# TensorE's moving tiles set 32 bytes past the weights' place, modulo 256 bytes

## The chip, the core and the metric

The kernel runs on one core of a Trainium2 chip. Its measure is device microseconds of one execution; several executions are timed and the median is given. Of the core's engines, TensorE multiplies (here "PE", and "PEld" for its weight loads), VectorE ("DVE") and ScalarE ("ACT") work element by element, GpSimd ("POOL") does a little, and SyncE ("SP") issues the transfers. SBUF is the on-chip memory that all operands of TensorE are read from: 128 partitions, and in each a tile is a run of bytes. PSUM holds the products.

## What is computed

Two blocks of a language model, one after the other, on 256 tokens of width 1024, in float32. The first has two layers of: MLP, a mixer of three kinds of attention, MLP. The second has one layer: a scan and a short convolution ("hybrid"), then 16 experts. MLP hidden width is 2816 (D_FF), an expert's 512; 16 learned tokens are put ahead of the 256 in the second block.

```python
def swiglu(x, wg, wu, wd):
    return (jax.nn.silu(x @ wg) * (x @ wu)) @ wd

def first_block(x, ...):
    for l in range(DEPTH):                       # 2 layers
        x = x + 0.5 * swiglu(rmsnorm(x, ffn1_norm[l]), ffn1_wg[l], ffn1_wu[l], ffn1_wd[l])
        h = rmsnorm(x, mix_norm[l]) @ w_in[l]
...
def second_block(x, ...):
    for l in range(DEPTH_2):                     # 1 layer
        u = rmsnorm_2(h, norm_mix[l])
        proj = u @ w_in[l]
...
        h = h + jnp.concatenate([y_ssd, y_sc], axis=-1) @ w_out[l]
        u2 = rmsnorm_2(h, norm_ffn[l])
        h = h + hier_moe(u2, ...)
...
    for e in range(N_EXPERTS):                   # in hier_moe, 16 experts
        h = jax.nn.silu(t @ w_gate[e]) * (t @ w_up[e])
        out = out + combine[:, e:e + 1] * (h @ w_down[e])
```

## The kernel before

**Products in three parts.** TensorE works on float32r operands. To keep float32 accuracy each operand is split in a high part (ScalarE, `split_high`) and a low part, the rest (VectorE, `split_low`), and each product is three matmuls, written by `mm3`: high x high, high weights x low activations, low weights x high activations. Each of the three has its own weight load of 128 columns; the activations stream past, 256 columns in most places.

**Weight units.** Weights come from memory in units of 1 MB, 2,048 float32 columns (8,192 bytes) in each partition, through three raw slots, three high and three low ones (`unit_raw`, `unit_high`, `unit_low`), eight raw and four split ones among the experts (`raw_x`, `high_x`, `low_x`). Semaphores order load, split, use and reuse; nothing plans the order but the program text, and each engine works its own list off from top to bottom.

**An MLP.** Eleven steps (STEPS), each with a gate unit, an up unit and a down unit. In `mlp_pe`, `projection` does 16 x 3 matmuls with the eight 128-row tiles of the normed activations, `down` another 16 x 3 with the 256 hidden features of that step, HH and HL. So a step is 96 projection matmuls and 48 down ones. The activations are the pair UH/UL in the first MLP of a layer and U2H/U2L in the second. The last step's hidden features are in HH_LAST/HL_LAST.

**Where else UH and UL are used.** As the moving operand of the mixer's input projection (`opening_unit`, `half_unit`) and output projection, and of the hybrid's output projection, there beside YH/YL. As the stationary operand, with the weights streaming, in the token units of the mixer's and hybrid's projections and in the experts: there `projection` (line 2677) holds UH[:, k, 0:P] or UL and streams 512 columns of a unit, and `down` (line 2698) does so with HH/HL.

**Places in SBUF.** Tiles that `sb(...)` makes are laid one behind the other in the order of the calls, each at a multiple of 32 bytes. The units come first, then X, TMP, UH, UL and so on. UH, UL, HH and HL have rows of TT = 272 columns of 4 bytes although most uses read 256 of them: UH[:, k, SEQ] starts at column META = 16 of row k. Behind all of these starts the arena, where `own(...)` puts the tiles of three stages over one another: "one" for the first block (PROJ, ROT; U2H, U2L, HH_LAST and HL_LAST lie over those), "two" for the hybrid (UNH, UNL, YH, YL, XS, ...), "moe" for the experts (XTK, YTH, the fourth split slots `unit_high3` and `unit_low3` over YH and YL, raw slots 3 to 7). Weight tiles inside a unit start at multiples of 512 bytes from its start.

Of the kernel before, what the change touches and what calls it, by code (L numbers as in the profile page):

```python
# [17 lines left out]
F32 = mybir.dt.float32  # L18
F32R = mybir.dt.float32r
# [14 lines left out]
NEG = -1e30  # L34
UNIT = 2048


# [112 lines left out]
def build(nc, a, out):  # L150

    ctx = ExitStack()
    with ctx:
# [5 lines left out]


        raw = [sb(f"unit_raw{i}", [P, UNIT]) for i in range(3)]
        high = [sb(f"unit_high{i}", [P, UNIT], F32R) for i in range(3)]
        low = [sb(f"unit_low{i}", [P, UNIT], F32R) for i in range(3)]
        X = sb("X", [P, KT, TT])
        TMP = sb("TMP", [P, KT, TT])
        UH = sb("UH", [P, KT, TT], F32R)
        UL = sb("UL", [P, KT, TT], F32R)
        STD = sb("STD", [P, TT])
        RSTD = sb("RSTD", [P, TT])
        SG = sb("SG", [P, 2, TT])  # L170
        H = sb("H", [P, 2, TT])
        HH = sb("HH", [P, 2, TT], F32R)
        HL = sb("HL", [P, 2, TT], F32R)
        K = sb("K", [P, K_COLS])
# [19 lines left out]
        one_b = sb("one_b", [P, P], BF16)  # L194
        arena = nc.sbuf_base if not callable(nc.sbuf_base) else nc.sbuf_base()
        psum = ctx.enter_context(nc.psum_tensor("psum", [P, 8, 512], F32))

# [71 lines left out]
        YH = own("two", "YH", [P, KT, T], F32R)  # L269
        YL = own("two", "YL", [P, KT, T], F32R)  # L270
        XS_AT = parts["two"]
        XS = own("two", "XS", [P, 16, TT])
# [53 lines left out]
        assert parts["moe"] <= YH_AT  # L326
        parts["moe"] = YH_AT
        high_x = high + [own("moe", "unit_high3", [P, UNIT], F32R)]
# [87 lines left out]

        U1 = UH[:, :, SEQ], UL[:, :, SEQ]
        U2 = U2H[:, :, :], U2L[:, :, :]
# [426 lines left out]
        def mixer_pe(pe, l, g, i):  # L845
            def opening_unit():
                unit_ready(pe, g, C1)
                for k in range(KT):
                    if k % 2 == 0:
                        pe.wait_ge(u_low, 4 * i + (k // 2 + 1))  # L850
                    for m in range(2):
                        w = slice(k * 256 + m * P, k * 256 + m * P + P)
                        mm = mm3(pe, psum[:, PROJ_BANK[0], m * T:(m + 1) * T], high[C1 % 3][:, w], low[C1 % 3][:, w],
                                 UH[:, k, SEQ], UL[:, k, SEQ], start=(m == 0 and k == 0), stop=(k == KT - 1))
                mm.then_inc(unit_used, 1)

            def half_unit(j, m):
                s = (C1 + j) % 3
                if j in TOKEN_UNITS:
                    t = slice(META + m * P, META + m * P + P)  # L860
                    for k in range(KT):
                        w = slice(k * 256, k * 256 + 256)
                        mm = mm3(pe, psum[:, PROJ_BANK[j], m * 256:m * 256 + 256], UH[:, k, t], UL[:, k, t],
                                 high[s][:, w], low[s][:, w], start=(m == 0 and k == 0), stop=(k == KT - 1))
                    return mm
                for k in range(KT):
                    w = slice(k * 256 + m * P, k * 256 + m * P + P)
                    mm = mm3(pe, psum[:, PROJ_BANK[j], m * T:(m + 1) * T], high[s][:, w], low[s][:, w],
                             UH[:, k, SEQ], UL[:, k, SEQ], start=(m == 0 and k == 0), stop=(k == KT - 1))
                return mm  # L870
# [83 lines left out]
            def out_part(k, ds_):  # L954

                u, m = OUT_OF[k]
                s = (C2 + u) % 3
                for d in ds_:
                    w = slice(m * D + d * P, m * D + d * P + P)
                    mm = mm3(pe, psum[:, d // 2, (d % 2) * T:(d % 2 + 1) * T], high[s][:, w], low[s][:, w],  # L960
                             UH[:, k, SEQ], UL[:, k, SEQ], start=(k == 0 and d % 2 == 0), stop=True)
                    if k == 5 and d % 2 and d < KT - 1:
                        mm.then_inc(PM.sem, PM.inc(f"x{d // 2}"))
                if ds_[-1] == KT - 1 and m == len(OUT_TILES[u]) - 1:
                    mm.then_inc(unit_used, 1)
# [159 lines left out]
        def mixer_act(act, l, g):  # L1125
# [30 lines left out]
            def feature_high(k):  # L1156
                act.wait_ge(PM.sem, PM.at(f"ot{k}", l))
                act.activation(UH[:, k, SEQ], psum[:, O_BANK, T:2 * T], ACT.Copy).then_inc(AM.sem, AM.inc(f"high{k}"))

            def out_high(mark, ready, k0, n, bank):  # L1160
                act.wait_ge(PM.sem, PM.at(ready, l))
                act.activation(UH[:, k0:k0 + n, SEQ], psum[:, bank, 0:n * T].rearrange("p (k t) -> p k t", k=n), ACT.Copy)\
                   .then_inc(AM.sem, AM.inc(mark))
# [113 lines left out]
        def mixer_dve(dve, l, g, i):  # L1277
# [78 lines left out]
            def feature_low(k):  # L1356
                dve.wait_ge(AM.sem, AM.at(f"high{k}", l))
                dve.tensor_tensor(UL[:, k, SEQ], psum[:, O_BANK, T:2 * T], UH[:, k, SEQ].bitcast(F32), ALU.subtract)\
                   .then_inc(DM.sem, DM.inc(f"low{k}"))

            def out_low(mark, ready, k0, n, bank):
                dve.wait_ge(AM.sem, AM.at(ready, l))
                dve.tensor_tensor(UL[:, k0:k0 + n, SEQ], psum[:, bank, 0:n * T].rearrange("p (k t) -> p k t", k=n),
                                  UH[:, k0:k0 + n, SEQ].bitcast(F32), ALU.subtract).then_inc(DM.sem, DM.inc(mark))

# [264 lines left out]
        def hybrid_pe(pe):  # L1630

            def z_unit(c):
# [3 lines left out]
                for i in range(8):  # L1636
                    n, kk = (i % 2, i // 2) if half == 0 else (i // 4, i % 4)
                    t = slice(META + n * P, META + n * P + P)
                    k = 4 * u + kk
# [222 lines left out]
            for u in range(8):  # L1862
# [10 lines left out]
                for d in range(KT):  # L1873
                    for a_ in range(2):
                        k = 2 * r + a_
                        xh, xl = (UH[:, k, SEQ], UL[:, k, SEQ]) if k < 8 else (YH[:, k - 8, :], YL[:, k - 8, :])
                        w = slice(a_ * D + d * P, a_ * D + d * P + P)
# [23 lines left out]
        def hybrid_act(act):  # L1901
# [88 lines left out]
            def y_high(n):  # L1990
                act.wait_ge(QM.sem, QM.at(f"f{n}"))
                c0, w = CHUNKS[n]
                for b in range(2):
                    ins = act.activation(UH[:, 4 * b:4 * b + 4, c0:c0 + w],
                                         psum[:, FEAT_B[b], :].rearrange("p (k t) -> p k t", k=4), ACT.Copy)
                ins.then_inc(BM.sem, BM.inc(f"uhy{n}"))
# [90 lines left out]
        def hybrid_dve(dve):  # L2087
# [96 lines left out]
            def y_low_of(n):  # L2184
                dve.wait_ge(BM.sem, BM.at(f"uhy{n}"))
                c0, w = CHUNKS[n]
                for b in range(2):
                    ins = dve.tensor_tensor(UL[:, 4 * b:4 * b + 4, c0:c0 + w], psum[:, FEAT_B[b], :].rearrange("p (k t) -> p k t", k=4),
                                            UH[:, 4 * b:4 * b + 4, c0:c0 + w].bitcast(F32), ALU.subtract)
                ins.then_inc(EM.sem, EM.inc(f"uly{n}"))  # L2190
# [929 lines left out]
```

## Time and profile before

| | us |
|---|---|
| median of 3 runs (1619.39 to 1624.73) | 1619.48 |
| the profiled execution | 1619.51 |
| its span, first to last instruction | 1617.7 |
| TensorE busy | 1573.6 |
| VectorE busy | 1139.4 |
| ScalarE busy | 862.4 |

A matmul's bar in the timeline is its whole latency, so bars of successive matmuls overlap; the distance from one start to the next is what a matmul takes of TensorE's time. In a timeline row the first number is the start and the second the length, both in us; then engine, line, operation, output <- moving operand, stationary operand, and shapes.

### The profile page before, as it was taken

How to read it: one execution, taken by the hardware profiler on the slowest of the kernel's cores; microseconds unless marked ns; L12 is line 12 of the kernel's file. 1: busy time of each engine (PE TensorE's matmuls, PEld its weight loads, DVE VectorE, ACT ScalarE, POOL GpSimd, SP SyncE). 2: the span in 40 equal slices, each digit the busy share in tenths (PEclk: the TensorE clock that was granted, in tenths of full speed). 3: DMA queues.
4: the chain of work that ended last, by engine and by line, in shares of the span. 5: the costliest groups of instructions: out<-in, count | busy, mean ns of one | idle time of the engine just before them, and what ended most of it. 6: DMA issues, size and time to landing. Idle time of an engine off the chain costs nothing.

```text
span 1617.7 us, 30373 instructions
## 1 busy us (share of the span) xinstructions
PE 1573.6 (97%) x11886; PEld 1477.5 (91%) x11886; DVE 1139.4 (70%) x1416; ACT 862.4 (53%) x1066; POOL 63.4 (4%) x53
## 2 busy tenths in 40 slices
PE   7999999999999999999999999999999989999998
PEld 6999998889999999998888999989999978888886
DVE  7655587776555665558767655568688678889887
ACT  5434455664443643345566444476544467667665
POOL 0000020000000000002100000010310000000000
PEclk9999999999999999999999999999999999999999
DMA  8666744136565576674314555645533659898992
GB/s 281 199 196 186 183 141 121 48 117 210 185 197 182 179 221 194 186 182 130 110 54 144 195 187 186 193 141 183 157 106 130 245 198 362 314 362 314 349 336 107
DMA packets 243793, 311.76 MB, mean 193 GB/s; under 512 B 51940, under 2 KB 183588, under 8 KB 243700
## 3 DMA queue, kind: packets, MB, share of 16 engines
q1 hardware_dynamic: 243088, 309.57, 59.5%
q8 instruction: 57, 0.93, 0.2%
q10 hardware_dynamic: 612, 0.96, 0.2%
q14 instruction: 36, 0.29, 0.1%
HBM read 306.97 MB, written 1.05 MB: 190 GB/s over the span
## 4 chain that ended last, share of the span: by engine, by line
PE 87%; DVE 6%; ACT 3%; DVEq 2%; issue 2%; DMA 0%; ACTq 0%; SPq 0%
PE psum L409 20%; PE psum L411 20%; PE psum L410 20%; PE psum L2687 3%; PE psum L2688 3%; PE psum L2689 3%; DVE unit_low L401 2%; PE psum L2713 2%; PE psum L2714 2%; PE psum L2715 2%; ACT unit_high L395 1%; PE psum L908 1%; PE psum L2633 1%; PE psum L917 1%; PE psum L892 1%
## 5 line engine op out<-in xcount | busy, mean ns | idle before, releaser
L401 DVE TENSOR_TENSOR unit_low<-unit_raw,unit_high 128x2048 fp32r<-128x2048 f32 (+1 forms) x186 | 426.2, 2293 | 208.3 <-ACT unit_high L395 208.1
L395 ACT ACTIVATE unit_high<-unit_raw 128x2048 fp32r<-128x2048 f32 (+1 forms) x186 | 347.3, 1871 | 131.8 <-PE psum L411 131.8
L409 PE MATMUL psum<-UH,unit_high 128*128 128x256 f32 x1120 | 318.5, 284 | 7.6 <-DVE UL L455 3.6
L410 PE MATMUL psum<-UL,unit_high 128*128 128x256 f32 x1120 | 315.4, 282 | 0.0
L411 PE MATMUL psum<-UH,unit_low 128*128 128x256 f32 x1120 | 315.2, 281 | 0.0
L2424 DVE TENSOR_TENSOR unit_low<-unit_raw,unit_high 128x2048 fp32r<-128x2048 f32 x96 | 215.4, 2285 | 20.8 <-ACT unit_high L2420 20.7
L409 PEld LDWEIGHTS psum<-UH,unit_high 128*128 128x128 f32 x1120 | 212.4, 190 | 10.7 <-DVE UL L455 3.9
L411 PEld LDWEIGHTS psum<-UH,unit_low 128*128 128x128 f32 x1120 | 212.5, 190 | 0.0
L410 PEld LDWEIGHTS psum<-UL,unit_high 128*128 128x128 f32 x1120 | 211.6, 189 | 0.1
L409 PE MATMUL psum<-U2H,unit_high 128*128 128x256 f32 x704 | 197.2, 280 | 2.3 <-DVE U2L L455 1.5
L410 PE MATMUL psum<-U2L,unit_high 128*128 128x256 f32 x704 | 196.4, 279 | 0.0
L411 PE MATMUL psum<-U2H,unit_low 128*128 128x256 f32 x704 | 196.3, 279 | 0.0
L2420 ACT ACTIVATE unit_high<-unit_raw 128x2048 fp32r<-128x2048 f32 x96 | 178.8, 1918 | 21.1 <-PE psum L411 9.1
L410 PE MATMUL psum<-HL,unit_high 128*128 128x256 f32 x640 | 179.4, 280 | 0.0
L411 PE MATMUL psum<-HH,unit_low 128*128 128x256 f32 x640 | 179.3, 280 | 0.0
L409 PE MATMUL psum<-HH,unit_high 128*128 128x256 f32 x640 | 178.9, 280 | 0.0
L409 PEld LDWEIGHTS psum<-U2H,unit_high 128*128 128x128 f32 x704 | 132.4, 188 | 3.1 <-DVE U2L L455 1.9
L410 PEld LDWEIGHTS psum<-U2L,unit_high 128*128 128x128 f32 x704 | 132.3, 188 | 0.1
L411 PEld LDWEIGHTS psum<-U2H,unit_low 128*128 128x128 f32 x704 | 132.3, 188 | 0.0
L409 PEld LDWEIGHTS psum<-HH,unit_high 128*128 128x128 f32 x640 | 121.1, 189 | 0.0
L410 PEld LDWEIGHTS psum<-HL,unit_high 128*128 128x128 f32 x640 | 120.4, 188 | 0.0
L411 PEld LDWEIGHTS psum<-HH,unit_low 128*128 128x128 f32 x640 | 120.3, 188 | 0.0
(498 smaller groups left out, 2940.4 us busy)
## 6 DMA issues: line engine op xcount, KB each, us to landing
unit_raw<-in_ffn_wg SPq DMA_DIRECT2D x44, 1024.0 KB
unit_raw<-in_ffn_wu SPq DMA_DIRECT2D x44, 1024.0 KB
unit_raw<-in_ffn_wd SPq DMA_DIRECT2D x44, 1024.0 KB
unit_raw<-in_w_in SPq DMA_DIRECT2D x32, 1024.0 KB
unit_raw<-in_expert_w_gate SPq DMA_DIRECT2D x32, 1024.0 KB, 6.9
unit_raw<-in_expert_w_up SPq DMA_DIRECT2D x32, 1024.0 KB, 7.8
unit_raw<-in_expert_w_down SPq DMA_DIRECT2D x32, 1024.0 KB, 6.3
unit_raw<-in_w_out SPq DMA_DIRECT2D x10, 1024.0 KB
```

Source lines behind the costliest of these rows:

```text
L395: act.activation(high[s][:, 0:w], raw[s][:, 0:w], ACT.Copy).then_inc(unit_high, 1)
L401: dve.tensor_tensor(low[s][:, 0:w], raw[s][:, 0:w], high[s][:, 0:w].bitcast(F32), ALU.subtract).then_inc(unit_low, 1)
L409: pe.matmul(dst, wh, xh, start=start, stop=False, skip_group_check=True)
L410: pe.matmul(dst, wh, xl, start=False, stop=False, skip_group_check=True)
L411: return pe.matmul(dst, wl, xh, start=False, stop=stop, skip_group_check=True)
L2420: act.activation(high_x[e % SPLITS][:, :], raw_x[(e + 3) % RAWS][:, :], ACT.Copy).then_inc(unit_high, 1)
L2424: dve.tensor_tensor(low_x[e % SPLITS][:, :], raw_x[(e + 3) % RAWS][:, :], high_x[e % SPLITS][:, :].bitcast(F32), ALU.subtract).then_inc(un ...
L2687: pe.matmul(psum[:, bank, :], UH[:, k, 0:P], high_x[s][:, w], start=(k == 0), stop=False)
L2688: pe.matmul(psum[:, bank, :], UL[:, k, 0:P], high_x[s][:, w], start=False, stop=False)
L2689: mm = pe.matmul(psum[:, bank, :], UH[:, k, 0:P], low_x[s][:, w], start=False, stop=(k == KT - 1))
L2713: pe.matmul(dst, hh[:, m, :], high_x[s][:, w], start=first, stop=False, skip_group_check=True)
L2714: pe.matmul(dst, hl[:, m, :], high_x[s][:, w], start=False, stop=False, skip_group_check=True)
```

## The change

- UH, UL, HH and HL lose their 16 unused columns: rows of 256 columns, 1,024 bytes. All uses with `SEQ` read the whole row instead. In the hybrid's output stage (`y_high`, `y_low_of`) and the token units, column numbers fall by META.
- A filler tile `phase` of 32 bytes (PHASE) stands ahead of UH, and HH and HL come right behind UL, so that all four start 32 bytes past a unit's start, modulo 256 (LINE).
- The arena's start is rounded up so that it too stands 32 bytes past, which it did before as well; in "two" XS and what follows it, and in "moe" the fourth split slots, start 32 bytes further on than by the old rule. With that raw slots 3 to 7 move as well.
- The tiles between (STD, RSTD, SG, H, K and the small ones) shift with their neighbours.

No instruction is added or removed, none changes its place in an engine's list, and shapes stay, except that HH, HL and one UH/UL step of VectorE and ScalarE are now one run of 512 columns instead of two of 256.

```diff
@@ -33,6 +33,9 @@
 EPS = 1e-6
 NEG = -1e30
 UNIT = 2048
+
+
+LINE, PHASE = 256, 32
 STEPS = FF // 256
...
@@ -158,19 +161,21 @@
             return ctx.enter_context(nc.semaphore(name))
+        UNITS_AT = ((nc.sbuf_base if not callable(nc.sbuf_base) else nc.sbuf_base()) + 31) // 32 * 32
         raw = [sb(f"unit_raw{i}", [P, UNIT]) for i in range(3)]
         high = [sb(f"unit_high{i}", [P, UNIT], F32R) for i in range(3)]
         low = [sb(f"unit_low{i}", [P, UNIT], F32R) for i in range(3)]
         X = sb("X", [P, KT, TT])
         TMP = sb("TMP", [P, KT, TT])
-        UH = sb("UH", [P, KT, TT], F32R)
-        UL = sb("UL", [P, KT, TT], F32R)
+        phase = sb("phase", [P, PHASE // 4])
+        UH = sb("UH", [P, KT, T], F32R)
+        UL = sb("UL", [P, KT, T], F32R)
+        HH = sb("HH", [P, 2, T], F32R)
+        HL = sb("HL", [P, 2, T], F32R)
         STD = sb("STD", [P, TT])
         RSTD = sb("RSTD", [P, TT])
         SG = sb("SG", [P, 2, TT])
         H = sb("H", [P, 2, TT])
-        HH = sb("HH", [P, 2, TT], F32R)
-        HL = sb("HL", [P, 2, TT], F32R)
         K = sb("K", [P, K_COLS])
         GC = sb("GC", [P, 96])
         CW = sb("CW", [P, 104])
...
@@ -193,6 +198,7 @@
         tri_b = sb("tri_b", [P, P], BF16)
         one_b = sb("one_b", [P, P], BF16)
         arena = nc.sbuf_base if not callable(nc.sbuf_base) else nc.sbuf_base()
+        arena += (UNITS_AT + PHASE - arena) % LINE
         psum = ctx.enter_context(nc.psum_tensor("psum", [P, 8, 512], F32))
...
@@ -268,6 +274,7 @@
         YH_AT = parts["two"]
         YH = own("two", "YH", [P, KT, T], F32R)
         YL = own("two", "YL", [P, KT, T], F32R)
+        parts["two"] += PHASE
         XS_AT = parts["two"]
         XS = own("two", "XS", [P, 16, TT])
         RAW_AT = parts["two"]
...
@@ -324,7 +331,7 @@
         YTH = own("moe", "YTH", [P, D], F32R)
         YTL = own("moe", "YTL", [P, D], F32R)
         assert parts["moe"] <= YH_AT
-        parts["moe"] = YH_AT
+        parts["moe"] = YH_AT + PHASE
         high_x = high + [own("moe", "unit_high3", [P, UNIT], F32R)]
         low_x = low + [own("moe", "unit_low3", [P, UNIT], F32R)]
         assert parts["moe"] <= XS_AT
...
@@ -414,7 +421,7 @@
         CASTS = ((id_b, K_ID), (tri_b, K_TRI), (one_b, K_ONE), (maskT_b, K_MASKT))
-        U1 = UH[:, :, SEQ], UL[:, :, SEQ]
+        U1 = UH[:, :, :], UL[:, :, :]
         U2 = U2H[:, :, :], U2L[:, :, :]
         def late_fold(dve, i):
...
@@ -958,7 +965,7 @@
                 for d in ds_:
                     w = slice(m * D + d * P, m * D + d * P + P)
                     mm = mm3(pe, psum[:, d // 2, (d % 2) * T:(d % 2 + 1) * T], high[s][:, w], low[s][:, w],
-                             UH[:, k, SEQ], UL[:, k, SEQ], start=(k == 0 and d % 2 == 0), stop=True)
+                             UH[:, k, :], UL[:, k, :], start=(k == 0 and d % 2 == 0), stop=True)
                     if k == 5 and d % 2 and d < KT - 1:
                         mm.then_inc(PM.sem, PM.inc(f"x{d // 2}"))
                 if ds_[-1] == KT - 1 and m == len(OUT_TILES[u]) - 1:
...
@@ -1155,11 +1162,11 @@
             def feature_high(k):
                 act.wait_ge(PM.sem, PM.at(f"ot{k}", l))
-                act.activation(UH[:, k, SEQ], psum[:, O_BANK, T:2 * T], ACT.Copy).then_inc(AM.sem, AM.inc(f"high{k}"))
+                act.activation(UH[:, k, :], psum[:, O_BANK, T:2 * T], ACT.Copy).then_inc(AM.sem, AM.inc(f"high{k}"))
             def out_high(mark, ready, k0, n, bank):
                 act.wait_ge(PM.sem, PM.at(ready, l))
-                act.activation(UH[:, k0:k0 + n, SEQ], psum[:, bank, 0:n * T].rearrange("p (k t) -> p k t", k=n), ACT.Copy)\
+                act.activation(UH[:, k0:k0 + n, :], psum[:, bank, 0:n * T].rearrange("p (k t) -> p k t", k=n), ACT.Copy)\
                    .then_inc(AM.sem, AM.inc(mark))
             high_of(3)
...
@@ -1355,13 +1362,13 @@
             def feature_low(k):
                 dve.wait_ge(AM.sem, AM.at(f"high{k}", l))
-                dve.tensor_tensor(UL[:, k, SEQ], psum[:, O_BANK, T:2 * T], UH[:, k, SEQ].bitcast(F32), ALU.subtract)\
+                dve.tensor_tensor(UL[:, k, :], psum[:, O_BANK, T:2 * T], UH[:, k, :].bitcast(F32), ALU.subtract)\
                    .then_inc(DM.sem, DM.inc(f"low{k}"))
             def out_low(mark, ready, k0, n, bank):
                 dve.wait_ge(AM.sem, AM.at(ready, l))
-                dve.tensor_tensor(UL[:, k0:k0 + n, SEQ], psum[:, bank, 0:n * T].rearrange("p (k t) -> p k t", k=n),
-                                  UH[:, k0:k0 + n, SEQ].bitcast(F32), ALU.subtract).then_inc(DM.sem, DM.inc(mark))
+                dve.tensor_tensor(UL[:, k0:k0 + n, :], psum[:, bank, 0:n * T].rearrange("p (k t) -> p k t", k=n),
+                                  UH[:, k0:k0 + n, :].bitcast(F32), ALU.subtract).then_inc(DM.sem, DM.inc(mark))
             projected(0)
             low_of(3)
...
@@ -1989,9 +1996,9 @@
             def y_high(n):
                 act.wait_ge(QM.sem, QM.at(f"f{n}"))
-                c0, w = CHUNKS[n]
+                t = slice((n - 1) * P, n * P)
                 for b in range(2):
-                    ins = act.activation(UH[:, 4 * b:4 * b + 4, c0:c0 + w],
+                    ins = act.activation(UH[:, 4 * b:4 * b + 4, t],
                                          psum[:, FEAT_B[b], :].rearrange("p (k t) -> p k t", k=4), ACT.Copy)
                 ins.then_inc(BM.sem, BM.inc(f"uhy{n}"))
...
@@ -2183,10 +2190,10 @@
             def y_low_of(n):
                 dve.wait_ge(BM.sem, BM.at(f"uhy{n}"))
-                c0, w = CHUNKS[n]
+                t = slice((n - 1) * P, n * P)
                 for b in range(2):
-                    ins = dve.tensor_tensor(UL[:, 4 * b:4 * b + 4, c0:c0 + w], psum[:, FEAT_B[b], :].rearrange("p (k t) -> p k t", k=4),
-                                            UH[:, 4 * b:4 * b + 4, c0:c0 + w].bitcast(F32), ALU.subtract)
+                    ins = dve.tensor_tensor(UL[:, 4 * b:4 * b + 4, t], psum[:, FEAT_B[b], :].rearrange("p (k t) -> p k t", k=4),
+                                            UH[:, 4 * b:4 * b + 4, t].bitcast(F32), ALU.subtract)
                 ins.then_inc(EM.sem, EM.inc(f"uly{n}"))
             def short_norm(j):
...
```

In the other places (lines 851 to 873, 1635, 1873) the same replacement is made: SEQ by the whole row, or META taken from a column number.

## Rows read from the trace of the kernel before

**Rows 1.** The page: engines (busy us, share, instructions), TensorE's clock in 40 slices
```profile
PE 1573.6 (97%) x11886; PEld 1477.5 (91%) x11886; DVE 1139.4 (70%) x1416; ACT 862.4 (53%) x1066; POOL 63.4 (4%) x53
...
PEclk9999999999999999999999999999999999999999
```

**Rows 2.** Windows: length, busy PE, PEld, DVE, ACT, POOL; clock, DMA share, GB/s
```profile
46.00:205.00 159.00, 159.00 (x1353) 159.00 (x1352) 93.57 (x82) 66.72 (x54) 0.00 (x0) 1.00 0.69 199
205.00:350.00 145.00, 138.96 (x1148) 125.06 (x1146) 107.62 (x269) 82.95 (x196) 15.19 (x8) 1.00 0.35 104
...
1400.50:1475.10 74.60, 74.60 (x349) 60.94 (x348) 65.80 (x51) 51.73 (x43) 0.00 (x0) 1.00 0.93 332
```

**Rows 3.** The page: the chain that ended last, by engine
```profile
PE 87%; DVE 6%; ACT 3%; DVEq 2%; issue 2%; DMA 0%; ACTq 0%; SPq 0%
```

**Rows 4.** TensorE's waits (us, times, longest), 205 to 350, then 1325 to 1600
```profile
PE psum L917 <- ACT QCOS L1140: 3.0, 5, 1.1
...
PE psum L2687 <- DVE unit_low L2424: 1.1, 1, 1.1
```

**Rows 5.** Timeline (start us, length), first MLP of layer one, TensorE
```profile
46.78 0.28 PE L409 MATMUL psum<-UH,unit_high 128*128 128x256 f32 x1
...
58.13 0.28 PE L409 MATMUL psum<-HH,unit_high 128*128 128x256 f32 x1
...
63.73 0.28 PE L409 MATMUL psum<-UH,unit_high 128*128 128x256 f32 x1
...
182.41 0.28 PE L409 MATMUL psum<-UH,unit_high 128*128 128x256 f32 x1
```

**Rows 6.** Timeline, second MLP of layer one, TensorE
```profile
379.94 0.28 PE L409 MATMUL psum<-U2H,unit_high 128*128 128x256 f32 x1
...
391.14 0.28 PE L409 MATMUL psum<-HH,unit_high 128*128 128x256 f32 x1
...
396.80 0.28 PE L409 MATMUL psum<-U2H,unit_high 128*128 128x256 f32 x1
...
514.82 0.28 PE L409 MATMUL psum<-U2H,unit_high 128*128 128x256 f32 x1
```

**Rows 7.** Timeline, HH_LAST's unit and YH's, TensorE
```profile
1053.70 0.28 PE L409 MATMUL psum<-HH_LAST,unit_high 128*128 128x256 f32 x1
...
1059.31 0.39 PE L1644 MATMUL psum<-unit_high,UH 128*128 128x512 f32 x1
...
1254.07 0.28 PE L410 MATMUL psum<-YL,unit_high 128*128 128x256 f32 x1
...
1265.05 0.28 PE L411 MATMUL psum<-YH,unit_low 128*128 128x256 f32 x1
```

**Rows 8.** Groups by line (busy us, mean ns of one, idle before)
```profile
L409 PE MATMUL psum<-UH,unit_high 128*128 128x256 f32 x1120 | 318.5, 284 | 7.6 <-DVE UL L455 3.6 <-issue 2.6 <-DVE PROJ L1286 0.9
```

**Rows 9.** Timeline, first projection of the mixer, TensorE
```profile
205.01 0.28 PE L409 MATMUL psum<-UH,unit_high 128*128 128x256 f32 x1
...
213.47 0.59 PE L432 MATMUL psum<-TMP,K 128*128 128x256 f32 x2
```

**Rows 10.** Timeline, experts, TensorE
```profile
1387.31 0.40 PE L2688 MATMUL psum<-unit_high,UL 128*128 128x512 f32 x1
...
1398.22 0.39 PE L2726 MATMUL psum<-RT,SEL 128*128 128x4 f32 x3
...
1409.32 0.39 PE L2687 MATMUL psum<-unit_high,UH 128*128 128x512 f32 x1
...
1412.12 0.39 PE L2713 MATMUL psum<-unit_high,HH 128*128 128x512 f32 x1
...
1417.71 0.39 PE L2687 MATMUL psum<-unit_high,UH 128*128 128x512 f32 x1
...
1487.20 0.40 PE L2715 MATMUL psum<-unit_low,HH 128*128 128x512 f32 x1
1487.44 0.40 PE L2713 MATMUL psum<-unit_high,HH 128*128 128x512 f32 x1
```

More of the change, by code:

```diff
@@ L853, in opening_unit @@
                         mm = mm3(pe, psum[:, PROJ_BANK[0], m * T:(m + 1) * T], high[C1 % 3][:, w], low[C1 % 3][:, w],
-                                 UH[:, k, SEQ], UL[:, k, SEQ], start=(m == 0 and k == 0), stop=(k == KT - 1))
+                                 UH[:, k, :], UL[:, k, :], start=(m == 0 and k == 0), stop=(k == KT - 1))
                 mm.then_inc(unit_used, 1)
@@ L859, in half_unit @@
                 if j in TOKEN_UNITS:
-                    t = slice(META + m * P, META + m * P + P)
+                    t = slice(m * P, m * P + P)
                     for k in range(KT):
@@ L868, in half_unit @@
                     mm = mm3(pe, psum[:, PROJ_BANK[j], m * T:(m + 1) * T], high[s][:, w], low[s][:, w],
-                             UH[:, k, SEQ], UL[:, k, SEQ], start=(m == 0 and k == 0), stop=(k == KT - 1))
+                             UH[:, k, :], UL[:, k, :], start=(m == 0 and k == 0), stop=(k == KT - 1))
                 return mm
@@ L1637, in z_unit @@
                     n, kk = (i % 2, i // 2) if half == 0 else (i // 4, i % 4)
-                    t = slice(META + n * P, META + n * P + P)
+                    t = slice(n * P, n * P + P)
                     k = 4 * u + kk
@@ L1875, in hybrid_pe @@
                         k = 2 * r + a_
-                        xh, xl = (UH[:, k, SEQ], UL[:, k, SEQ]) if k < 8 else (YH[:, k - 8, :], YL[:, k - 8, :])
+                        xh, xl = (UH[:, k, :], UL[:, k, :]) if k < 8 else (YH[:, k - 8, :], YL[:, k - 8, :])
                         w = slice(a_ * D + d * P, a_ * D + d * P + P)
```

## The prediction

> **What bounds the kernel.** First the page's engine rows: TensorE 97% busy, VectorE 70%, ScalarE 53%, the granted clock at nine tenths or more in every slice [rows 1], 1.00 in the windows of the steady stages [rows 2], which is the 2.4 GHz level; the chain that ended last is 87% PE [rows 3]. A reader should see one engine and no cold clock. Then TensorE's waits by stage: busy for 159.00 of 159 us between 46 and 205 [rows 2]; busy for 138.96 of 145 in the first mixer (205 to 350) [rows 2], where the longest wait, for ScalarE's QCOS, sums to 3.0; and one wait of 1.1 us in the experts (1325 to 1600) [rows 4]. So nearly every nanosecond between two matmul starts is on the path, and what matters is not how long a matmul is drawn (0.28 us, its latency) but the pitch from one start to the next. The timeline gives it: count matmuls between two rows, divide.
>
> I call phase the distance of a tile's start from the weight units' start, modulo 256 bytes. From the sizes: raw, high and low units are whole multiples of 256, so phase 0; X and TMP hold 8,704 bytes = 34 x 256. UH and UL thus stand at 0, but column 16 is 64 bytes in and a row of 272 columns is 4 x 256 + 64, so UH[:, k, SEQ] stands at 64(k+1): 64, 128, 192, 0 and again. HH is at 128 and 192, HL at 0 and 64. The arena starts at 32, with 1,024-byte rows in U2H, HH_LAST, YH: 32 for all. Weight columns are always at 0.
>
> **Pitch before.** The same step of 96 projection and 48 down matmuls, all 128x256 against 128x128 weights, runs in two places with other moving tiles:
> - First MLP: eight steps 46.78 to 182.41, 16.95 us each. The 96 with UH/UL take 46.78 to 58.13, 118.2 ns each; the 48 with HH/HL 58.13 to 63.73, 116.7 ns [rows 5].
> - Second MLP: eight steps 379.94 to 514.82, 16.86 us each. With U2H/U2L 379.94 to 391.14, 116.7 ns; HH/HL 391.14 to 396.80, 117.9 ns [rows 6].
> - HH_LAST behind U2 (every moving tile at 32): 1053.70 to 1059.31, 48 in 5.61, 116.9; YH/YL, also at 32: 1254.07 to 1265.05, 94 in 10.98, 116.8 [rows 7].
>
> Same shape, same weights' place, same engine; only the moving address differs. Constant phase 32 gives 116.7 each time, the row stride of 64 costs 1.5 to 1.6 ns. HH loses 1.2 ns or nothing at the same address, depending on what ran before it: the offset between weight load and stream seems to be carried over. With UH, HH and HH_LAST all at 32 no such change is left, so I take 116.7 for all. That is also 280 periods of 2.4 GHz for 256 columns, and the floor of every 256-column row here.
>
> **The change part by part.** No instruction is added, removed or moved; tiles move.
>
> 1. UH/UL in MLP one of each layer: a step falls from 16.95 to 144 x 116.67 = 16.80, 0.154 us. Eleven steps, two layers: 22 x 0.154 = **-3.4 us**.
> 2. HH/HL in MLP two of each layer: 16.86 to 16.80, 0.06 us, ten steps twice: **-1.2 us**.
> 3. UH in mixer projection, output projection and the hybrid's output: 1,120 triples with UH [rows 8] less 704 in MLPs (2 x 22 units x 16) leave 416 x 3 = 1,248 matmuls. Their first 72: 205.01 to 213.47, 117.5 ns [rows 9], 0.8 above 116.67: 1.0 us. TensorE waits about 6 of 145 us there [rows 2], so I count **-0.9**.
> 4. Experts, where roles are turned: UH or HH is stationary, 512 weight columns stream. Before, UH is at 64k (no column offset) and the stream at 0, or 32 in the fourth slot; afterwards stationary 32 against stream 0, or 64 in the fourth slot. This pair, 32 behind, is shown by no long stretch. The nearest rows: a stretch of gate and up matmuls through all four slots, 1387.31 to 1398.22, 47 in 10.91, 232.1 ns; and a unit in the fourth slot alone, the only one offset by 32, 1409.32 to 1412.12, 12 in 2.80, 233.3 [rows 10]. I take 233.3 for all afterwards, since it is twice 116.7, the number of the pairs at constant 32: 768 x 1.2 = +0.9. The 360 down matmuls with HH (24 from 1412.12 to 1417.71, 232.9 each) give 0.14. **+1.0 us**. Ends: -1.0 (goes the other way by as much) to +3.7 (1,128 matmuls of 232.4 ns slower by 1.4%, UH's loss).
> 5. Token units (192 matmuls with UH stationary): no more than 1.6 ns either way, 0.3 us; none taken.
> 6. VectorE and ScalarE write HH, HL and UH at new places. No row gives an address a price on them: I take none. In the MLP they are busy 93.57 and 66.72 of 159 us, so a cover of 40% lies over them; in the experts VectorE's 65.80 of 74.60 us would have to grow by 13% [rows 2].
> 7. Raw slots 3 to 7 go from 32 to 64; DMA is busy 0.93 of an expert pass [rows 2], the thinnest cover here. TensorE waits for a unit 1.1 us in 275 [rows 4], so transfers would have to slow by several per cent to show. None taken.
>
> Sum: -3.4 - 1.2 - 0.9 + 1.0 = -4.5. The profiled execution took 1619.51 us (span 1617.7 and 1.8 around it), 0.03 above the median; 1619.5 - 4.5 = **1615.0 us**.
>
> **A rule against it.** The two MLPs show 118.2 and 116.7 ns for one shape at two addresses [rows 5, 6]. The Trainium skill, "TensorE: Matmul & The Clock Gate", Part 2, section "Step-by-step: what each phase is for", says that the streamed operand and the weight load have independent read ports and that loading the next weights takes no bandwidth from the running matmul; "SBUF — State Buffer", section "SBUF: two separate sides", names the port pair shared by VectorE and GpSimd as the only contention between engines. By that rule an address cannot matter and the sum would be 0; the trace disagrees by 1.5 ns a matmul.
>
> **Rivals.**
> - No effect: addresses do nothing, and the difference between the MLPs comes of something else that stays, or of a part of the address that the change leaves (tile distance beyond 256 bytes, say: the arena stands an odd number of 256-byte lines past the units, UH afterwards an even one, and all my rows at 32 are in the arena). Against: UH's rows cover both kinds of line. Price: parts 1 to 3 vanish, experts +-1: 1618.5 to 1620.5. Chance 0.08.
> - The experts pay nothing or gain (their pitch follows UH now being constant, as the MLPs' does): -5.5 to -6.5, 1613 to 1614. Chance 0.12.
> - The experts pay UH's 1.4%: +3.7, net -1.8, 1617.7. Chance 0.08.
> - Slower: stationary 32 bytes behind is a bad pair, each of 1,128 matmuls at 240 ns, the longest among the experts' starts within a unit (1487.20 to 1487.44) [rows 10], 7.6 over their mean: +8.6, net +3.1, 1622.6. It decides from 4.9 ns a matmul on. For it: no row has this pair over many matmuls. Against: a unit offset by 32 the other way runs at 233.3, and no stretch of one layout [rows 5 to 10] stands over 1.4% above the best. Chance 0.03.
> - Much faster: 280 periods for 256 columns is itself a phase cost, and a tile at 32 from a common line gets rid of it: 7 ns on some 5,000 matmuls, -35 us. Against: U2, HH_LAST and YH are at 32 already and run at 116.7. Chance 0.02.
>
> **How the numbers follow.** Forecast 0.67 for 1614 to 1616.5 around 1615.0. Its neighbours (experts free, experts dear) reach 1613 and 1617.7; I take 1612.8 to 1618.2, which leaves out the slower and the much faster case and most of the no-effect case, about 0.12. A measurement of this kernel tells 0.5% (8.1 us) from no change; -4.5 us is 0.28%, the whole gain without the experts' loss 0.34%. Same therefore holds forecast, both expert cases, no effect and most of the slower case, 0.95; faster by more than 8.1 us needs a lower floor, 0.04 with the unknown; slower by as much, 0.01.
>
> **What would show it.** Afterwards: a step of the first MLP at 16.80 us, equal to the second's 16.80; UH/UL and HH/HL stretches at 116.7 in both; eight steps of either at 134.4 us. In the experts, the same 47-matmul stretch at 10.97 instead of 10.91, and the four passes together 1 us longer. VectorE's and ScalarE's splits unchanged, TensorE's waits too. I am wrong in the cause if MLP one stays at 16.95, wrong in the size if the floor is not 116.7 for UH outside the arena, and wrong in sign only if the experts' matmuls rise by 5 ns.

## The result, and the profile after

| | before | after |
|---|---|---|
| median, us (lowest to highest of 18; one of before, 1726.12, is an outlier) | 1621.95 (1619.11 to 1625.37) | 1618.89 (1616.32 to 1621.06) |
| ratio of the two, with its 95% interval | | 0.9978 (0.9971 to 0.9986) |
| the profiled execution | 1619.51 | 1620.87 |
| its span | 1617.7 | 1619.1 |
| its mean granted clock | 0.997 | 0.989 |

The kernel became faster by 0.22%, 3.6 us by the ratio (2.3 to 4.7). The forecast of -4.5 is a ratio of 0.9972 and lies in the interval; 1618.89 lies 0.7 us above the range that was given, 1612.8 to 1618.2. The two profiled executions alone would say the opposite, +1.4 us. Both facts have to be accounted for, and the pitch of the matmuls (the time from one start to the next) comes first.

The page after: engines, granted clock, and the chain that ended last by engine:

```profile
PE 1574.9 (97%) x11886; PEld 1478.1 (91%) x11886; DVE 1139.6 (70%) x1416; ACT 862.7 (53%) x1066; POOL 63.4 (4%) x53
...
PEclk9999999999999999999999999999999989999999
...
PE 85%; DVE 7%; ACT 3%; DVEq 2%; issue 1%; DMA 1%; SPq 0%; ACTq 0%
```

Counts of instructions and the busy time of VectorE and ScalarE stand within 0.3 us of [rows 1]; TensorE is drawn busier, and one slice of the clock shows an 8 (it will turn out not to be where the time went). No group of the page says what changed. The timeline of the changed kernel does, at the same matmuls as [rows 5] (first MLP) and [rows 6] (second MLP):

```profile
47.39 0.28 PE L416 MATMUL psum<-UH,unit_high 128*128 128x256 f32 x1
...
58.59 0.28 PE L416 MATMUL psum<-HH,unit_high 128*128 128x256 f32 x1
...
64.19 0.28 PE L416 MATMUL psum<-UH,unit_high 128*128 128x256 f32 x1
...
181.79 0.28 PE L416 MATMUL psum<-UH,unit_high 128*128 128x256 f32 x1
...
381.02 0.28 PE L416 MATMUL psum<-U2H,unit_high 128*128 128x256 f32 x1
...
392.23 0.28 PE L416 MATMUL psum<-HH,unit_high 128*128 128x256 f32 x1
...
397.82 0.28 PE L416 MATMUL psum<-U2H,unit_high 128*128 128x256 f32 x1
...
515.42 0.28 PE L416 MATMUL psum<-U2H,unit_high 128*128 128x256 f32 x1
```

The 96 projection matmuls now take 11.20 us in the first MLP (11.35 before), the 48 with HH 5.60 or 5.59 in both (5.66 before in the second), and eight steps 134.40 us in both: 16.80 us a step, 116.67 ns a matmul. The mixer's first projection and the experts, against [rows 9] and [rows 10]:

```profile
204.19 0.28 PE L416 MATMUL psum<-UH,unit_high 128*128 128x256 f32 x1
...
212.59 0.38 PE L439 MATMUL psum<-TMP,K 128*128 128x256 f32 x1
...
1388.07 0.40 PE L2695 MATMUL psum<-unit_high,UL 128*128 128x512 f32 x1
...
1399.04 0.28 PE L2733 MATMUL psum<-RT,SEL 128*128 128x4 f32 x2
```

The projection's 72 take 8.40 us (8.46 before), the experts' 47 gate and up matmuls 10.97 (10.91 before).

**Where the profiled execution lost it again.** Both kernels have 11,886 matmuls in the same order, so the start of the n-th can be subtracted from the start of the n-th. After minus before moves in two ways:

| stretch (us of before) | change in it | what runs |
|---|---|---|
| up to 40 | +0.6 | start |
| 40 to 205, 548 to 736 | -3.1 | first MLPs |
| 357 to 521, 889 to 1053 | -1.2 | second MLPs |
| 205 to 357, 736 to 889, 1053 to 1290, jumps left out | -0.6 | mixers and hybrid |
| 1290 to 1590 | +0.6 | experts |
| 280 to 305, 521 to 548, 788 to 812 | +2.2, +1.3, +1.5 | three jumps |

Without the start and the jumps that is -4.3 us; with them +1.3, which is the profiled difference to 0.1. Windows at the jumps, first of the kernel before, then after (length, busy PE, PEld, DVE, ACT, POOL with counts; clock, DMA share, GB/s):

```profile
277.00:285.00 8.00, 6.90 (x59) 6.00 (x59) 5.96 (x23) 4.49 (x16) 0.04 (x1) 1.00 0.29 68
540.00:544.00 4.00, 3.95 (x33) 3.96 (x34) 2.53 (x2) 3.98 (x4) 0.00 (x0) 1.00 0.03 8
803.00:807.00 4.00, 4.00 (x36) 3.83 (x36) 2.29 (x11) 1.56 (x7) 0.00 (x0) 1.00 0.04 8
...
1301.00:1312.00 11.00, 7.09 (x41) 6.78 (x41) 7.41 (x34) 6.79 (x10) 0.00 (x0) 0.69 0.10 31
```

```profile
277.00:285.00 8.00, 7.40 (x40) 6.98 (x39) 4.24 (x18) 3.39 (x14) 0.00 (x0) 0.57 0.28 66
540.00:544.00 4.00, 3.57 (x17) 3.58 (x18) 3.06 (x3) 3.98 (x4) 0.00 (x0) 0.57 0.04 10
803.00:807.00 4.00, 4.00 (x23) 4.00 (x22) 1.56 (x9) 1.26 (x6) 0.00 (x0) 0.57 0.00 0
...
1301.00:1312.00 11.00, 6.78 (x38) 6.52 (x38) 7.09 (x34) 7.01 (x10) 0.00 (x0) 0.53 0.13 33
```

In the first three places TensorE starts 17 to 40 matmuls instead of 33 to 59: the granted clock there is 0.57 instead of 1.00, most of each window being at the 1.2 GHz level. They lie in the mixers and between two layers; TensorE had been busy for 12.00 of the 12 us ahead of the first, 9.99 of the 12 ahead of the second (with a wait of 2.4 us for UL) and 11.88 of the 13 ahead of the third. The fourth pair, 1301 to 1312, is the slice with the 8. The kernel before has a stretch at the lower level there too, at 0.69, though its page shows a 9, and the lag is the same on both sides of it (+0.7 at 1301 and at 1325). In the start, 0 to 40, the granted clock is 1.00 before and 0.91 after, beside the +0.6 of that row. Stretches at 1.2 GHz don't come with the change alone: the trace of the kernel before has none between 40 and 1300, that of the changed kernel at distance 224 (below) none either, and that of the kernel with the old stride shifted by 32 bytes (below) has one at 282.50 to 286.20 (0.54) and one at 545 to 549 (0.57). Nor is the clock of the kernel before the same each time. Of 31 executions of it that ran beside the experiments, the ten at a mean clock of 0.997 took 1618.67 to 1619.72 us, the four at 0.991 took 1624.28 to 1625.15. The kernel after had none above 0.995 in 18. At 0.993 and 0.994, where both have executions, the median of before is 1621.5 (12) and of after 1618.8 (8).

### The profile page after: what moved, and what is told of

Its sections match the earlier page's. It is cut to its first block, busy times and chain, and to the rows that moved or that the text cites. A ratio compares the mean times of both kernels' runs of the same rounds, so it can differ in the third digit from the quotient of the medians.

```text
span 1619.1 us, 30373 instructions
## 1 busy us (share of the span) xinstructions
PE 1574.9 (97%) x11886; PEld 1478.1 (91%) x11886; DVE 1139.6 (70%) x1416; ACT 862.7 (53%) x1066; POOL 63.4 (4%) x53
## 4 chain that ended last, share of the span: by engine, by line
PE 85%; DVE 7%; ACT 3%; DVEq 2%; issue 1%; DMA 1%; SPq 0%; ACTq 0%
PE psum L416 19%; PE psum L417 19%; PE psum L418 19%; PE psum L2694 3%; PE psum L2696 3%; PE psum L2695 3%; DVE unit_low L408 2%; PE psum L2720 2%; PE psum L2722 2%; PE psum L2721 2%; ACT unit_high L402 1%; PE psum L915 1%; PE psum L2640 1%; PE psum L924 1%; PE psum L899 1%
```

## The experiments

"Distance" below is the start of the streamed tile less the start of the weight tile loaded beside it, modulo 256 bytes. The pitch is the mean start-to-start time within one stage of the trace, in ns, stretches at 1.2 GHz left out. The theory: the distance sets the pitch. Its rivals: the row stride of 272 columns costs by itself; or the moving tile's own place counts, and not its distance to the weights.

### Every tile at distance 0, 64 or 224

```diff
-LINE, PHASE = 256, 32
+LINE, PHASE = 256, 0
...
-        phase = sb("phase", [P, PHASE // 4])
+        phase = sb("phase", [P, 64])
```

> The changed kernel with PHASE 0 in place of 32 (the filler is 256 bytes): rows of 1,024 bytes stay, but UH, UL, HH, HL and the whole arena stand at the same place as the weight units modulo 256. If the place matters (32 is a cheap one), the pitch of UH, U2H and HH in the MLPs rises from 116.67 to 118.3 ns or more, and since U2H, YH and UNH are hit too, 8,200 matmuls by 1.6 ns make the kernel some 10 us slower than the changed one, over the kernel before. If it is only the changing phase (the row stride of 64) that costs, the pitch stays at 116.67 and the time that of the changed kernel, 1618.9.

Measured: 1638.37 us (1635.85 to 1639.13), ratio 1.0103 (1.0086 to 1.0119): slower than the kernel before and than the changed one, although its rows are as constant and as short as the changed kernel's. The timeline of this kernel, first MLP and experts:

```profile
48.39 0.28 PE L416 MATMUL psum<-UH,unit_high 128*128 128x256 f32 x1
...
59.91 0.28 PE L416 MATMUL psum<-HH,unit_high 128*128 128x256 f32 x1
...
186.63 0.28 PE L416 MATMUL psum<-UH,unit_high 128*128 128x256 f32 x1
...
1409.82 0.40 PE L2695 MATMUL psum<-unit_high,UL 128*128 128x512 f32 x1
...
1420.54 0.17 PE L2733 MATMUL psum<-RT,SEL 128*128 128x4 f32 x1
```

The 96 take 11.52 us and eight steps 138.24: 120.0 ns. But the experts' 47 take 10.72 instead of 10.97: 228.1 ns instead of 233.4. So a constant row is worth nothing by itself; the value 32 is what counts, and for 512 columns against 128 the order is the other way round.

```diff
-LINE, PHASE = 256, 32
+LINE, PHASE = 256, 64
```

and the same with 224.

> PHASE 64. If only odd multiples of 32 are cheap: pitch 118 or more in all MLPs. If any constant phase is cheap: 116.67.

> PHASE 224, which is 32 bytes behind the weights' place where 32 is ahead of it. If the distance counts without its sign: 116.67 in the MLPs as at 32. If the weight load must come behind the stream: more than 118. In the experts the roles turn, so that stationary is then 32 ahead of the stream: the place theory expects there what the MLPs show at 32.

One execution each: 1626.27 us at 64 and 1625.79 at 224. The pitch is 117.8 in every MLP at 64, 118.3 at 224; gate and up matmuls of the experts 232.4 and 233.2. Every constant distance has a price of its own, and 32 is the best of these four.

### The experts' old rows in the changed kernel

```diff
+        EXP_AT = UNITS_AT + (9 * UNIT + 2 * KT * TT) * 4
+        UHE = nc.alloc_sbuf_tensor_at("UHE", [P, KT, TT], F32R, offset=EXP_AT)
+        ULE = nc.alloc_sbuf_tensor_at("ULE", [P, KT, TT], F32R, offset=EXP_AT + KT * T * 4)
...
-                        pe.matmul(psum[:, bank, :], UH[:, k, 0:P], high_x[s][:, w], start=(k == 0), stop=False)
+                        pe.matmul(psum[:, bank, :], UHE[:, k, 0:P], high_x[s][:, w], start=(k == 0), stop=False)
```

> The changed kernel, but the experts' stationary activations are written to rows of 272 columns again, at 0, 64, 128, 192 from the weights' place (two tiles laid over UH and UL); all else as changed. If the changed stationary place costs the experts 0.6 to 1.0 us, the gate and up pitch falls back from 233.3 to about 232.0, and the kernel is 0.9 us faster than the changed one, 1618.0. If the stationary place does nothing, 233.3 stays.

Measured: 1618.73 us (1616.01 to 1620.46), ratio 0.9985 (0.9975 to 0.9994), not to be told from the changed kernel's 0.9978. The trace tells them apart. Timeline of this kernel, the same 47 matmuls of the experts:

```profile
1386.62 0.39 PE L2698 MATMUL psum<-unit_high,ULE 128*128 128x512 f32 x1
...
1397.52 0.28 PE L2736 MATMUL psum<-RT,SEL 128*128 128x4 f32 x2
```

10.90 us, the 10.91 of before, with 232.0 ns for 233.3, while the MLPs stay at 116.67. (The fourth slot stays where the changed kernel has it, at 64.) The experts' loss is there, comes from UH's new rows, and is under 1 us: too small for the timing.

### The other distances

UH, UL, HH and HL are put at one distance, the arena (U2, HH_LAST, YH) at another:

```diff
+        region = sb("region", [P, 64 + 2 * KT * T + 4 * T])
+        R_AT = UNITS_AT + (9 * UNIT + 2 * KT * TT) * 4 + PHASE_A
+        UH = nc.alloc_sbuf_tensor_at("UH", [P, KT, T], F32R, offset=R_AT)
...
-        arena += (UNITS_AT + PHASE - arena) % LINE
+        arena += (UNITS_AT + PHASE_B - arena) % LINE
```

> UH, UL, HH and HL at 96 and the arena (U2H, U2L, HH_LAST, YH) at 128 from the weights' place, all with rows of 1,024 bytes. So far a constant place gives 120.0 ns at 0, 116.67 at 32, 117.78 at 64 and 118.33 at 224. If the distance sets the pitch by a smooth law, 96 and 128 lie between 116.7 and 118.3. If 116.67 is the floor, neither is below it; if 32 is only the best of the four places tried, one of them may be.

> The same with UH and HH at 160 and the arena at 192. The mean of the four places of the kernel before (64, 128, 192, 0) was 118.27 when each lasts three matmuls; if each place had its own price, 128 and 192 together with 120.0 and 117.78 would have to average to that: (473.1 - 237.8) / 2 = 117.65 each. If a change of place costs by itself, both constant places are cheaper than that.

One execution each: 1640.57 us with 96 and 128, 1619.94 with 160 and 192. UH at 96 runs at 120.0 ns, U2 at 128 (with HH at 96 between) at 118.7, UH at 160 at 120.0, and U2 at 192 at 113.4. Timeline of the second kernel, steps of its first MLP (160) and second MLP (192) in layer one, then its first MLP in layer two:

```profile
47.92 0.28 PE L417 MATMUL psum<-UH,unit_high 128*128 128x256 f32 x1
...
65.20 0.28 PE L417 MATMUL psum<-UH,unit_high 128*128 128x256 f32 x1
...
383.76 0.28 PE L417 MATMUL psum<-U2H,unit_high 128*128 128x256 f32 x1
...
394.65 0.28 PE L417 MATMUL psum<-HH,unit_high 128*128 128x256 f32 x1
...
570.00 0.28 PE L417 MATMUL psum<-UH,unit_high 128*128 128x256 f32 x1
...
587.09 0.28 PE L417 MATMUL psum<-UH,unit_high 128*128 128x256 f32 x1
```

With 192 the 96 take 10.89 us, 113.4 ns: the "floor" of 116.67 is none. At 160 (UH, UL, HH and HL) a step takes 17.28 us in layer one and 17.09 in layer two, with the same tiles and the same code: the distance fixes most of the pitch, not all of it. HH at its 160 shows the same: behind U2 at 192, in the second MLP, its 48 take 394.65 to 400.28, 117.3 ns, where they take 120.0 behind UH at 160 in the first.

### The old stride, shifted by 32 bytes

```diff
+        phase = sb("phase", [P, 8])
         UH = sb("UH", [P, KT, TT], F32R)
...
+        arena += (UNITS_AT + 32 - arena) % 256
```

This is the kernel before with UH's rows at distances 96, 160, 224, 32 and again, instead of 64, 128, 192, 0; the arena is kept at 32.

> The kernel before with one filler of 32 bytes ahead of UH and its rows of 272 columns kept: UH[:, k, SEQ] stands at 96, 160, 224, 32 in turn, HH at 160 and 224, HL at 32 and 96, the arena as before at 32. If the row stride is what costs, the UH pitch stays near 118.3; if the distance of 32 from any multiple of 64 is cheap, it falls to 116.7.

One execution: 1627.71 us. UH's pitch rises from 118.27 to 118.88, U2's stays at 116.7. Most of the lost time is HH's, now at 160, 224, 32 and 96: from 116.7 to 118.6 ns in the first MLPs and from 117.9 to 119.9 in the second, some 960 matmuls each, 3.9 us together, where UH's 0.6 ns on about 3,300 matmuls make 2.0. The plain mean of the constant prices is 118.6 for this mixture (120.0, 119.3 as the mean of both layers, 118.3, 116.7) and 117.5 for before's (117.8, 118.7, 113.4, 120.0); measured 0.3 and 0.8 above. In these two cases UH, with a stride that walks through the distances, pays about their mean, its share of bad ones included, and a bit more.

### UH and UL alone

```diff
-        HH = sb("HH", [P, 2, T], F32R)
-        HL = sb("HL", [P, 2, T], F32R)
...
         H = sb("H", [P, 2, TT])
+        skip = sb("skip", [P, 56])
+        HH = sb("HH", [P, 2, TT], F32R)
+        HL = sb("HL", [P, 2, TT], F32R)
```

> The changed kernel with HH and HL as in the kernel before (rows of 272 columns at 128 and 192, 0 and 64), all else as changed. By the sum of the prediction HH's term is 1.2 us of 4.5: its pitch should return to 117.2 on average, and UH's stay at 116.67. If the phase carries over from HH to UH, UH's pitch rises as well behind each down unit.

One execution: 1621.62 us. Timeline of this kernel, one step of each MLP of layer one:

```profile
47.52 0.28 PE L417 MATMUL psum<-UH,unit_high 128*128 128x256 f32 x1
...
58.72 0.28 PE L417 MATMUL psum<-HH,unit_high 128*128 128x256 f32 x1
...
64.38 0.28 PE L417 MATMUL psum<-UH,unit_high 128*128 128x256 f32 x1
...
392.27 0.28 PE L417 MATMUL psum<-HH,unit_high 128*128 128x256 f32 x1
...
397.93 0.28 PE L417 MATMUL psum<-U2H,unit_high 128*128 128x256 f32 x1
```

UH runs at 116.7 (11.20 us for 96), HH at its old places at 117.9 (5.66 for 48) in both MLPs, where before it took 5.60 in the first. So HH's price at one address depends on what ran ahead of it: behind tiles at constant 32 it pays 1.2 ns, behind the old UH nothing. Moving HH along with UH was needed: left behind, the first MLPs would have lost 0.06 us a step there.

### The weights moved instead

```diff
+        gap = sb("gap", [P, PHASE // 4])
         high = [sb(f"unit_high{i}", [P, UNIT], F32R) for i in range(3)]
         low = [sb(f"unit_low{i}", [P, UNIT], F32R) for i in range(3)]
         X = sb("X", [P, KT, TT])
         TMP = sb("TMP", [P, KT, TT])
-        phase = sb("phase", [P, PHASE // 4])
```

All moving tiles stay where the changed kernel has them; the high and low slots go up by 32, so that the distance is 0 again.

> The changed kernel with the 32-byte filler between the raw and the high slots in place of ahead of UH: UH, UL, HH, HL and the arena stay at 32 from the raw slots, the high and low slots in use by the first block move to 32 as well. If the pitch follows the distance between the streamed tile and the loaded weights, it is now 0 and the MLPs run at 120.0 ns as with PHASE 0 (some 1638 us in all, but the experts at 227.9 in three of four slots); if it follows the tiles' own place, or the raw slots', it stays at 116.67 and 1618.9.

One execution: 1637.09 us. Timeline of this kernel, first MLP and experts:

```profile
47.67 0.28 PE L416 MATMUL psum<-UH,unit_high 128*128 128x256 f32 x1
...
59.19 0.28 PE L416 MATMUL psum<-HH,unit_high 128*128 128x256 f32 x1
...
185.91 0.28 PE L416 MATMUL psum<-UH,unit_high 128*128 128x256 f32 x1
...
1406.91 0.39 PE L2695 MATMUL psum<-unit_high,UL 128*128 128x512 f32 x1
...
1417.68 0.28 PE L2733 MATMUL psum<-RT,SEL 128*128 128x4 f32 x2
```

Eight steps take 138.24 us, to the hundredth what distance 0 took with both at 0. The moving tiles' own places did not change, their pitch went from 116.67 to 120.0. The rival of the moving tile's own place is out for this pair of places: it is the distance. In the experts the fourth slot, in the arena, did not move with the others: three slots are at distance 0 and one is not, and the 47 take 10.77 us, 229.1 ns, between the 228.1 of all four at 0 and the 233.4 of the changed kernel.

### Both best distances at once

Experts on tiles of their own at distance 0 (`UHE`, `ULE`, `HHE`, `HLE`, over the region of UH to HL), the fourth split slots at 0 too, and the MLPs at 32 or at 192:

```diff
-LINE, PHASE = 256, 32
+LINE, PHASE_A, PHASE_B, PHASE_E = 256, 192, 192, 0
...
+        EXP_AT = UNITS_AT + (9 * UNIT + 2 * KT * TT) * 4 + PHASE_E
+        UHE = nc.alloc_sbuf_tensor_at("UHE", [P, KT, T], F32R, offset=EXP_AT)
...
+        HHE = nc.alloc_sbuf_tensor_at("HHE", [P, 2, T], F32R, offset=EXP_AT + 2 * KT * T * 4)
...
-        parts["moe"] = YH_AT + PHASE
+        parts["moe"] = YH_AT + (LINE - PHASE_B) % LINE
```

> The changed kernel with its MLPs at 32, and with the experts' activations and fourth split slot at 0, where the run with PHASE 0 showed 227.9 ns for their matmuls against 233.3. If that pitch belongs to the pair (both operands at one place, 512 columns streaming), 1,128 matmuls gain 5.4 ns each, 6.1 us: some 1612.8 where the changed kernel stands at 1618.9. If it belonged to something else in that kernel (the arena's raw slots, XTK), the experts stay at 233 and the time at 1618.9.

> UH, UL, HH, HL and the arena at 192 from the weights' place (64 bytes behind), the experts' activations and fourth split slot at 0. In the run with the arena at 192 and UH at 160, U2H's matmuls took 113.4 ns, 3.3 less than at 32. If each place has its own price whatever stands beside it, some 7,400 matmuls of the first block and YH's stand at 113.4: 24 us less than the kernel with 32 and experts at 0 (1615.2), about 1591. If 113.4 needs its neighbours at another place, the pitch stays above 116 and the time near 1615.

With 32 for the MLPs: 1615.23 us (1612.45 to 1616.98), ratio 0.9965 (0.9953 to 0.9977). With 192: **1595.67 us** (1593.47 to 1597.84), ratio **0.9846** (0.9829 to 0.9862), 1.3% below the changed kernel by the two ratios. Timeline of the kernel with 192, both MLPs of layer one, HH_LAST's unit and the experts:

```profile
46.30 0.28 PE L422 MATMUL psum<-UH,unit_high 128*128 128x256 f32 x1
...
57.18 0.28 PE L422 MATMUL psum<-HH,unit_high 128*128 128x256 f32 x1
...
176.86 0.28 PE L422 MATMUL psum<-UH,unit_high 128*128 128x256 f32 x1
...
372.45 0.28 PE L422 MATMUL psum<-U2H,unit_high 128*128 128x256 f32 x1
...
503.01 0.28 PE L422 MATMUL psum<-U2H,unit_high 128*128 128x256 f32 x1
...
1031.96 0.28 PE L422 MATMUL psum<-HH_LAST,unit_high 128*128 128x256 f32 x1
...
1037.40 0.39 PE L1657 MATMUL psum<-unit_high,UH 128*128 128x512 f32 x1
...
1364.13 0.40 PE L2701 MATMUL psum<-unit_high,ULE 128*128 128x512 f32 x1
...
1374.85 0.28 PE L2739 MATMUL psum<-RT,SEL 128*128 128x4 f32 x2
...
1388.58 0.47 PE L2726 MATMUL psum<-unit_high,HHE 128*128 128x512 f32 x1
...
1394.12 0.39 PE L2700 MATMUL psum<-unit_high,UHE 128*128 128x512 f32 x1
```

Eight steps take 130.56 us in either MLP, 113.33 ns a matmul; the 96 with UH 10.88 us; the experts' 47 take 10.72. At the same matmul this kernel is ahead of the kernel before by 11.8 us at the end of the last row of [rows 6], by 21.7 at HH_LAST and by 23.2 in the experts. The mixers gave almost nothing back (0.3 us between 205 and 357), though their projections stream UH at the better distance too. And the experts gave 3.3 us between 1331 and 1590, where 768 matmuls by 4.2 ns and 360 by 5.1 make 5.1: the down unit in the rows, 24 matmuls, takes 5.54 instead of 5.59, where 24 by 227.9 would be 5.47. The trace shows where part of it stays: between 1331 and 1590, 36 distances between two starts are longer than 260 ns, where the kernel before has 23, and they hold 11.2 us instead of 7.1. Of the 13 that are new, eight follow the first matmul with HH on a unit (305 to 312 ns to the next start, 226 to 239 before), and the other five stand where TensorE goes from UH to HH or back. Why they are longer was not tried.

Last, the same kernel with everything, weights too, 64 bytes further up:

```diff
+        lead = sb("lead", [P, 16])
         UNITS_AT = ((nc.sbuf_base if not callable(nc.sbuf_base) else nc.sbuf_base()) + 31) // 32 * 32
```

> The version with MLPs at 192 and experts at 0, all of it 64 bytes further on (a filler ahead of the units), so that every distance stays and every place changes. If only distances count: 113.3 ns in the MLPs, 227.9 in the experts, and 1595.7 us within the spread of runs. If the place in memory counts, the MLPs leave 113.3.

One execution: 1594.55 us, MLPs at 113.33 ns, experts at 227.9. So a shift of everything by 64 bytes does nothing, which is the other half of the test with the weights moved.

## Why the prediction was right in its pitch and wrong in its range

Its steps, in its own order:

- **What bounds the kernel** (start-to-start time of the matmuls on the path): right. Every kernel that changed the pitch changed the time with it, from 1594.55 to 1640.57 us, without an instruction added or removed.
- **Part 1, UH/UL, -3.4**: 16.80 us a step as forecast; -3.1 by the same matmuls, without the first steps, which lie in the start and in a jump of the table above.
- **Part 2, HH/HL in the second MLPs, -1.2**: 134.40 us for eight steps, -1.2. The run with UH alone shows that this part is HH's own, and that HH behind the new UH would have cost.
- **Part 3, other uses of UH, -0.9**: mis-sized. The pitch fell as forecast (8.46 to 8.40 for 72), but only 0.6 us came out of the mixers and the hybrid together. Outside the jumps, pair by pair, the starts of matmuls that stream UH or UL one after the other came closer by 0.8 us in all (about 1,000 pairs, the 0.8 ns of the forecast), and all other distances there grew by 0.1. So the price was right, and what the forecast left out is that fewer than its 1,248 matmuls follow one another back to back, and that a little was lost beside them.
- **Part 4, experts, +1.0**: the 47 matmuls at 10.97, as forecast; the whole +0.6, so over-sized by 0.4: in the trace the down matmuls with HH stand at 233.0 ns before and 233.1 after and pay nothing. The choice of 233.3 for the unseen pair was right, and the run with the old rows shows the cause.
- **Parts 5 to 7, nothing**: no trace shows a cost on VectorE, ScalarE or the transfers. VectorE's busy time went up by 0.2 us in all, ScalarE's by 0.3, and TensorE's one wait for a unit in the experts is 1.0 us after, 1.1 before. The view of TensorE's waits of the changed kernel, 205 to 350 and 1325 to 1600 (us, times, longest):

```profile
PE psum L924 <- ACT QCOS L1147: 2.6, 5, 0.7
...
PE psum L2694 <- DVE unit_low L2431: 1.0, 1, 1.0
```

By the same matmuls these sum to -4.3, forecast -4.5; the 18 executions of each say -3.6 (-2.3 to -4.7).

**The step that failed** is the base: "0.03 above the median; 1619.5 - 4.5 = 1615.0", with the opening's "no cold clock". That reading was wrong for the very trace it was made on: between 1301 and 1312 the kernel before ran at 0.69, and a slice of 40 us still shows a 9. The three executions shown were a narrow sample: the profiled one ran at 0.997, the top of what this kernel shows, and 18 executions have a median of 1621.95. Of the 3.9 us between 1615.0 and 1618.89, 2.5 are this base (1621.95 - 1619.48), and 1.4 that the medians differ by 3.1 and not by 4.5. The range was built of pitches alone and had no term for stretches at 1.2 GHz. The three jumps at such stretches took 2.2, 1.3 and 1.5 us in one execution, together more than the whole gain, and the kernel before itself spreads from 1619.1 to 1625.4. The highest of the three executions shown, 1624.73, was there to be read: less 4.5 it is 1620.2, beyond the range's end of 1618.2. Why the changed kernel has more of those stretches than the one before (mean clock 0.9923 over 18 executions, 0.9946 over 31) was not settled: the experiments' kernels, faster and slower ones, mean 0.9924 over 33, and no run isolates it.

The rivals: "no effect" is out by the pitch, and so is the part of the address beyond 256 bytes, as UH (by the prediction's count on lines of the other kind than the arena) runs at the arena's 116.67; "slower" and "experts pay 1.4%" are out by 10.97. "Much faster" named the right mechanism, that 280 periods of 2.4 GHz are themselves a price of the distance, and dismissed it because tiles at 32 ran at 116.7 already. That argument holds for 32, and the change didn't bring -35 us; but it was then generalised to "the floor of every 256-column row here", which 113.33 at 192 refutes.

The rule weighed in the prediction was that of the Trainium skill, "TensorE: Matmul & The Clock Gate", Part 2, "Step-by-step: what each phase is for": the next weights load beside a running matmul without taking bandwidth from it. With weights and moving tiles of the same shapes and only their distance changed, these runs show 113.33 to 120.0 ns; for float32r operands the measurement decides against the conclusion that the place of the two tiles cannot matter. What in the chip makes it matter, the read of the weights beside the stream or something else, no run here shows.

## What to carry to other kernels

Where matmuls run back to back, read their start-to-start time from the timeline and compare the same shape in two places: a difference of 1% at equal shape can be a matter of where the tiles stand, and here, with TensorE busy nearly throughout, that was worth up to 1.5% of the kernel. Then try all eight distances at steps of 32 bytes on the chip, since the best one is a different one for each shape (192 for 256 streamed columns, 0 for 512 here) and one good value is no floor. Read the granted clock in windows of a few us, not in the page's 40 slices, which hid a stretch at 0.69. And take the base of a forecast of tenths of a per cent from many executions with their granted clocks, not from the three at hand.

## What the runs showed that was not expected

| distance, bytes | 0 | 32 | 64 | 96 | 128 | 160 | 192 | 224 |
|---|---|---|---|---|---|---|---|---|
| 256 columns, ns | 120.0 | 116.7 | 117.8 | 120.0 | 118.7 | 120.0 or 118.7 | 113.3 | 118.3 |

- 113.33, 116.67 and 120.0 ns are 272, 280 and 288 periods of 2.4 GHz. The same three-part product on the same operands differs by 5.9% between the best and the worst place.
- For 512 streamed columns against 128 stationary ones, distance 0 gives 227.9 ns, the other placements tried 232.0 to 233.3. Place 0, the worst for the MLPs, is the best for the experts.
- The pitch depends on more than the distance, as if it had a memory: at distance 160 it is 120.0 ns through the whole first MLP of layer one and 118.7 through that of layer two, and HH at its old place pays 1.2 ns or nothing, depending on the tiles streamed ahead of it.
- The hybrid's tiles UNH and UNL, whose rows of 272 columns walk through the distances wherever they start, hardly react: 125.2 to 126.1 ns for 272 streamed columns and 117.3 to 118.6 for 256, over all kernels.
